# Layer 0 of a two-layer decoder on eight cores: which PSUM banks its jobs use, what stands ahead of the evacuations, and where ten column sums are issued

## The chip, the cores and the metric

The kernel runs on all eight cores of one Trainium2 chip. Each core computes 176 output tokens on its own; the cores exchange nothing. The metric is the device time of one execution on the slowest core, in microseconds (us). A core's engines work in parallel, each through its own instructions in order: TensorE (PE in the rows; PEld is its weight load), VectorE (DVE), ScalarE (ACT), GpSimd (POOL) and SyncE (SP), which issues nearly all DMAs. They wait for each other by semaphores.

## The reference

Two layers (one self layer, one cross layer) over 1024 tokens of width 1024, all in float32. What matters here is layer 0, cut to its shapes:

```
h = rms_norm(x, g0);  z = h @ w_in                    # 1024 -> 1024
y_main = pool_mixer(z[:768], w_pool) * pool_scale      # causal means over 2/4/8/16 tokens, then a small matmul
k, v = rms_norm(mem, gm) @ w_mkv                       # 256 memory tokens, 4 heads of 64
y_mem = softmax(q k^T / 8) v, with q = z[768:]
x = x + rms_norm([y_main, y_mem] @ w_out, g1)
h = rms_norm(x, g2)
x = x + rms_norm((silu(h @ w_gate) * (h @ w_up)) @ w_down, g3)   # inner width 2816
```

Then one shared K/V is projected, and layer 1 (dilated attention, memory attention, the same feed-forward) follows for the core's 176 tokens.

## The kernel before, in words

Activations lie transposed: features on the 128 partitions, tokens along the free axis (1024 tokens in the first projection, 592 from the pooling on, 176 at the end). A float32 product is computed as three passes of a reduced-precision matmul: each operand is cut into a high part (ScalarE copies) and a low part (VectorE subtracts), and `step` (L541 on) issues high x high, high x low, low x high. So each weight tile of 512 KB goes through four hands: SP loads it (L1846), ScalarE writes WH (`weights_hi`, L1018), VectorE writes WL (`weights_lo`, L1367), TensorE uses it.

The work is a list of jobs (`plan_jobs`, L90 on), one per weight tile, in a fixed order: in 6, in 7, in 3, memk 0, memk 1, memv 0, memv 1, in 4, in 5, in 1, in 2, in 0 (the projection of tile m, and the memory's keys and values), then six pool jobs (tiles 3, 4, 5, 2, 0, 1), eight out jobs, then gate and up jobs of the feed-forward. Six weight slots are used in turn: the load of job j waits until job j-6 has finished on TensorE. ScalarE and VectorE split the weights `look(j)` jobs ahead (L230), at the top of their step for job j, that is ahead of what that step does for job j itself.

Each job writes to the PSUM banks that `plan_jobs` names (eight banks, 0 to 7; a pair is two neighbours). A job's matmuls wait (`begin`) until the last job on the same banks has been read (`BANK_FREE`): `read_by["d"]` counts VectorE's reads and `read_by["a"]` ScalarE's.

Three places of layer 0 matter:

The front. The projection jobs give sums in PSUM that VectorE evacuates into ZB (L1630) with a row of reciprocal norms, RS. RS comes out of PSUM by a ScalarE copy (`rows_out`, signalled as `rows_copied` 1), after the memory tensor has come in and has been split. After in 7, VectorE takes the reciprocals of the memory's norms (L1635, L1636), TensorE spreads them over a row (`norm_rows`, L636), and both are wanted for the memory's keys. The keys' evacuation is `keys_out` (KM, L1382). Then the memory attention runs in units of 128 tokens, one stage of each per projection job: scores (L675), maximum (VectorE L1506), exponentials (ScalarE L1114), the sums' reciprocal (`mem_inverse`, L1514), the product with it (`mem_probs`, ScalarE), transposes (L692), values (L703). In between VectorE computes the pooling windows (L1418 on).

The pooling and the output projection. Pool job n is evacuated by ScalarE into HH and by VectorE into HL (`low`, L1355). The first out job needs these tiles one after another (`mixed0`), the last being tile 1, from the last pool job.

The start of the feed-forward. The first four jobs (gate 0, up 0, gate 1, up 1) run together over the eight tiles of h, as these get ready. The mean square of x is summed by column sums: TensorE multiplies 128 columns of SS (the running sum of squares) or of the last square by a column of ones (`norm_cols_of`, L626 and L629, five chunks each, two passes per chunk). They stand ahead of the eighth tile. ScalarE then takes the root once gate 0 is finished, loads the table for silu, VectorE inverts, TensorE spreads the result (L841), ScalarE copies the row to RSTD, and VectorE evacuates gate 0 with it (GT, L1674). The next job, gate 2, uses gate 0's banks.

Of the kernel before, what the change touches and what calls it, by code (L numbers as in the profile page):

```python
# [15 lines left out]
P = 128  # L16
D = 1024
S = 1024
KT = D // P
# [37 lines left out]
MEM_AFTER = 1  # L57
MIX_K = ((0, 1), (0, 1, 2), (1, 2))
# [35 lines left out]
def plan_jobs():  # L94
# [16 lines left out]
    for m in (6, 7) + POOL_IN:  # L111
        if m == POOL_IN[0]:

            add("in", 0, m, KT, (4, 5), "d")
            for m in range(2):
                add("memk", 0, m, KT, pair(2), "d")
            b = pair(2)
            for c in range(2):
                add("memv", 0, c, 4, b, "a" if c else None)
        else:  # L120
            add("in", 0, m, KT, pair(2), "d")
    turn[0] = 0
    for m in POOL_OUT:
        add("pool", 0, m, 3, pair(3), "d")
    turn[0] = 0
    for m in range(KT):
        add("out", 0, m, KT, pair(3), "a")
# [102 lines left out]
def look(j):  # L230

    if j in LAST:
# [10 lines left out]
def build(nc, w_all, x_src, x_tok, x_slots, mem_t, mem_tok, pos, gains, consts, masks, out_t):  # L243
    with ExitStack() as ctx:
# [288 lines left out]
        def _(pe):  # L533
# [87 lines left out]

            def norm_cols_of(norm, chunks, sums, last, added, adds, squared, squares):
# [37 lines left out]
            def mem_score(l, u):  # L660
                n, a, w = mem_units(l)[u]
                q = QM0 if l == 0 else QM1
                if u == 0:
# [6 lines left out]
                    pe.wait_ge(read_by["a"], READ[J["memv", l, 1]][1])  # L670
# [25 lines left out]
            def mem_pv(l, u):  # L696
                n, a, w = mem_units(l)[u]
                pt = PTM0 if l == 0 else PTM1
                pe.wait_ge(m_copied, n + 1)
# [73 lines left out]
            for n, m in enumerate((6, 7) + POOL_IN):  # L773
# [3 lines left out]
                if n == 2:  # L777
                    memory_keys(0, 0)

                    pe.wait_ge(rows_copied, 1)  # L780
# [7 lines left out]
            for n, m in enumerate(POOL_OUT):  # L788
# [4 lines left out]
                if n in (0, 3, 4):  # L793
                    pe.wait_ge(mix_lo, (3, 5, 6)[(0, 3, 4).index(n)])
                ks = MIX_K[m % 3]
# [30 lines left out]
            for i in range(KT):  # L826
                pe.wait_ge(h_lo, i + 1)
                if i == KT - 1:
                    norm_cols_of(N_X0, slots, SS, SQ[1], ss2, NADD, sq2, KT)
                rh, rl = hcut(i)  # L830
                for n, j in enumerate(js):
# [12 lines left out]
                    ins = step(out0(j), wh[:, i, :], wl[:, i, :], rh, rl, i == 0, i == KT - 1)  # L844
# [167 lines left out]
        def _(act):  # L1012
# [173 lines left out]
            for j, o in enumerate(JOBS):  # L1186
# [21 lines left out]
                if (o.kind, o.l) == ("out", 0):  # L1208
# [12 lines left out]
                    if o.i == KT - 1:  # L1221
# [5 lines left out]
                        stream(0, slice(0, NS), 8 * 2, lambda k: HH[:, k, :], sq0, ss0)  # L1227
                        root(N_X0, (0, 5))
# [111 lines left out]
        def _(dve):  # L1340
# [279 lines left out]
            for j, o in enumerate(JOBS):  # L1620
                if (o.kind, o.l) not in (("gate", 1), ("up", 1)) and j not in KEYS_LATE:
                    weights_lo(j + look(j))
                if (o.kind, o.l) == ("in", 0):
                    n = o.i - NMT if o.i >= NMT else POOL_IN.index(o.i)
                    if o.i == 6:
                        dve.wait_ge(rows_copied, N_SRC + 1)
                    if o.i < NMT:
# [5 lines left out]
                    if o.i == 7:  # L1633
                        dve.wait_ge(root_done, N_MEM + 1)
                        V.reciprocal(RCM[:, :], RC[:, 8:10])  # L1635
                        V.reciprocal(RC[:, 8:10], RC[:, 8:10]).then_inc(inv_done, 1)  # L1636
                        for n in range(2):
                            select(n, QM0[:, n, :], ZB[n][:, PAD:])
                if j in POOL_ROUND:
                    n = POOL_ROUND.index(j)  # L1640
                    if n == 1:
                        mem_inverse(0)
# [20 lines left out]
                if (o.kind, o.l, o.i) == ("out", 0, KT - 1):  # L1663
                    keys_out(J["memk", 1, 0])
                    invert(N_Y0, (0, 5))
                    stream(0, N_Y0, Y, slice(0, NS), 8 * 1, 8 * 2)
# [350 lines left out]
```

## Time and profile before

| | |
|---|---|
| Median of three runs | 997.83 us (997.0 to 998.42) |
| The profiled execution's own time | 999.39 us |
| Its span, slowest core (core 5) | 997.6 us; the cores' spans run from 990.2 to 997.6 us |
| Busy share | PE 95%, PEld 91%, DVE 51%, ACT 42%, POOL 6% |
| The chain that ended last, by engine | PE 85%, DVE 5%, ACT 4%, DMA 2%, SP's queue 2%, issue 1%, POOL 1% |
| A high copy of a weight tile (L1018), mean | 1012 ns |
| A low part of a weight tile (L1367), mean | 1190 ns |

The span is one core's time from its first to its last instruction. The chain is followed back from the last instruction, at each step to what released it; what is not on it costs nothing at present. Where a row ends in square brackets, these say how long the engine had been idle before and what ended that idle time. A duration of a matmul includes its way through the array, so that consecutive ones overlap: the pace is read from the starts.

### The profile page before, as it was taken

How to read it: one execution, taken by the hardware profiler on the slowest of the kernel's cores; microseconds unless marked ns; L12 is line 12 of the kernel's file. 1: busy time of each engine (PE TensorE's matmuls, PEld its weight loads, DVE VectorE, ACT ScalarE, POOL GpSimd, SP SyncE). 2: the span in 40 equal slices, each digit the busy share in tenths (PEclk: the TensorE clock that was granted, in tenths of full speed). 3: DMA queues.
4: the chain of work that ended last, by engine and by line, in shares of the span. 5: the costliest groups of instructions: out<-in, count | busy, mean ns of one | idle time of the engine just before them, and what ended most of it. 6: DMA issues, size and time to landing. Idle time of an engine off the chain costs nothing.

```text
span 997.6 us, 15503 instructions; the slowest of 8 cores (990.2 to 997.6 us)
## 1 busy us (share of the span) xinstructions
PE 949.4 (95%) x6594; PEld 905.1 (91%) x6594; DVE 507.9 (51%) x796; ACT 416.8 (42%) x738; POOL 55.3 (6%) x76
## 2 busy tenths in 40 slices
PE   4968999999999999999999999999999998999996
PEld 3767778999899999999999999999967888999996
DVE  4286777329363321233333233457674316888863
ACT  5654456434332222222221122325444456776661
POOL 0000000110000000000000000020024212000001
PEclk9979999999999999999999999999899999999998
DMA  8921004530322222222222222236311225777781
GB/s 264 323 100 58 16 14 130 183 101 27 119 80 71 83 85 85 81 71 82 85 85 82 69 82 64 83 92 207 101 61 52 77 106 149 250 237 244 219 247 37
DMA packets 33575, 114.77 MB, mean 115 GB/s; under 512 B 3851, under 2 KB 5771, under 8 KB 33035
## 3 DMA queue, kind: packets, MB, share of 16 engines
q1 hardware_dynamic: 32211, 111.32, 36.1%
q10 hardware_dynamic: 1296, 2.47, 0.9%
q8 instruction: 52, 0.85, 0.3%
q14 instruction: 16, 0.13, 0.0%
HBM read 113.05 MB, written 0.72 MB: 114 GB/s over the span
## 4 chain that ended last, share of the span: by engine, by line
PE 85%; DVE 5%; ACT 4%; DMA 2%; SPq 2%; issue 1%; POOL 1%; POOLq 0%; DVEq 0%; ACTq 0%
PE PP L552 56%; PE PP L605 10%; PE PP L606 4%; PE PP L590 4%; DMA MR<-in_mem 2%; PE PP L721 1%; SPq L1856 1%; PE PP L750 1%; PE PP L965 1%; PE PP L966 1%; PE PP L967 1%; PE PP L736 1%; SPq L1850 1%; PE PP L692 1%; DVE WL L1367 1%
## 5 line engine op out<-in xcount | busy, mean ns | idle before, releaser
L1367 DVE TENSOR_TENSOR WL<-WR,WH 128x1024 fp32r<-128x1024 f32 (+2 forms) x178 | 210.6, 1190 | 173.0 <-ACT WH L1018 172.4
L552 PE MATMUL PP<-HH,WH 128*128 128x296 f32 (+1 forms) x880 | 200.4, 305 | 3.1 <-DVE GT L1674 2.4
L1018 ACT ACTIVATE WH<-WR 128x1024 fp32r<-128x1024 f32 (+2 forms) x178 | 179.3, 1012 | 51.4 <-DMA WR<-in_w 51.1
L552 PE MATMUL PP<-HH,WL 128*128 128x296 f32 (+1 forms) x880 | 199.2, 303 | 0.0
L552 PE MATMUL PP<-HL,WH 128*128 128x296 f32 (+1 forms) x880 | 199.0, 303 | 0.0
L552 PEld LDWEIGHTS PP<-HH,WH 128*128 128x128 f32 x880 | 145.4, 190 | 5.1 <-DVE WL L1367 2.7
L552 PEld LDWEIGHTS PP<-HL,WH 128*128 128x128 f32 x880 | 145.6, 190 | 0.5
L552 PEld LDWEIGHTS PP<-HH,WL 128*128 128x128 f32 x880 | 145.0, 190 | 0.4
L605 PE MATMUL PP<-H,WH 128*128 128x352 f32 x352 | 98.2, 359 | 2.1 <-DVE H L1355 2.1
L606 PE MATMUL PP<-H,WL 128*128 128x176 f32 x352 | 86.7, 246 | 0.0
L552 PE MATMUL PP<-IL,WH 128*128 128x296 f32 x352 | 76.7, 299 | 0.0
L552 PE MATMUL PP<-IH,WH 128*128 128x296 f32 x352 | 76.6, 299 | 0.0
L552 PE MATMUL PP<-IH,WL 128*128 128x296 f32 x352 | 76.4, 298 | 0.0
L605 PEld LDWEIGHTS PP<-H,WH 128*128 128x128 f32 x352 | 67.1, 191 | 2.3 <-issue 2.3
L606 PEld LDWEIGHTS PP<-H,WL 128*128 128x128 f32 x352 | 68.3, 194 | 0.0
L1780 POOL TENSOR_TENSOR SS<-SS,SQ 128x176 f32<-128x176 f32 (+1 forms) x30 | 28.2, 941 | 641.7 <-ACT SQ L1058 641.7
L1238 ACT ACTIVATE GT<-GT 128x592 f32<-128x592 f32 x22 | 15.4, 698 | 101.0 <-DVE GT L1674 101.0
L552 PEld LDWEIGHTS PP<-IH,WL 128*128 128x128 f32 x352 | 57.3, 188 | 0.0
L552 PEld LDWEIGHTS PP<-IH,WH 128*128 128x128 f32 x352 | 57.2, 188 | 0.0
L552 PEld LDWEIGHTS PP<-IL,WH 128*128 128x128 f32 x352 | 57.1, 188 | 0.0
L1018 ACT ACTIVATE IH<-PRD 128x592 fp32r<-128x592 f32 x22 | 15.4, 699 | 99.8 <-DVE PRD L1677 99.8
L552 PE MATMUL PP<-XH,WH 128*128 128x512 f32 x128 | 41.9, 409 | 13.1 <-DVE XL L1355 13.1
(198 smaller groups left out, 1396.3 us busy)
## 6 DMA issues: line engine op xcount, KB each, us to landing
WR<-in_w SPq DMA_DIRECT2D x172, 512.0 KB, 3.9
WR<-in_w SPq DMA_DIRECT2D x16, 384.0 KB, 3.2
XS<-in_x SPq DMA_DIRECT2D x8, 512.0 KB, 11.8
XT<-in_x_tok SPq DMA_DIRECT2D x8, 512.0 KB, 19.6
X<-in_slots ACTq DMA_DIRECT2D x8, 296.0 KB, 8.1
MR<-in_mem SPq DMA_DIRECT2D x2, 1024.0 KB, 15.4
WR<-in_w SPq DMA_DIRECT2D x6, 192.0 KB, 2.4
MT<-in_mem_tok SPq DMA_DIRECT2D x1, 1024.0 KB, 25.4
```

The source lines that it names most:

```text
L552: ins = MM(o, w, r, start=first and n < len(outs), stop=last and n >= 2 * len(outs))
L590: ins = MM(o, w, right[:, k, :], start=first and i == 0, stop=final and i == len(order) - 1)
L605: MM(o, wh[:, i, :], both, start=first and i == 0, stop=False)
L606: ins = MM(o[:, 0:NQ], wl[:, i, :], right[:, k, 0, :], start=False, stop=end)
L692: ins = nc.tensor.transpose(mem_bank(l)[h // 2][:, tw * i:tw * i + w], pm[0:w, h, P * t:P * (t + 1)], IDENT[0:w, 0:w])
L721: ins = MM(bank(4 + g)[0:QT, 0:w], QF[r, m, QT * t:QT * (t + 1)], KF[m][r, :], start=True, stop=True)
L736: ins = nc.tensor.transpose(b[:, QT * (n % 5):QT * (n % 5 + 1)], SB[u % 2][0:QT, a:a + P], IDENT[0:QT, 0:QT])
L750: ins = MM(bank(PV_BANK[u % 3])[r, QT * g:QT * (g + 1)], VF[0:w, V_BASE[g] + i, DH * j:DH * (j + 1)], PT[u][0:w, V_BASE[g] + i, :], start= ...
L1018: return A(dst, src, ACT.Copy, scale=scale)
L1238: A(g, g, ACT.Silu).then_inc(silued, 1)
L1367: V.tensor_tensor(lo[:, 0:w], raw[:, 0:w], as_f32(hi[:, 0:w]), ALU.subtract).then_inc(w_lo_dve, 1)
L1780: G.tensor_tensor(ss, ss, sq[k % 2], ALU.add).then_inc(added, 1)
```

## The change

It touches layer 0 only.

- Banks (`plan_jobs`): memk 0 goes to bank 7, memk 1 to bank 0, memv to bank 1 (before: 0, 2, 0). The last pool job goes to banks 6 and 7 (before: 4 and 5), and the out jobs begin with banks 4 and 5 (before: 0 and 1). TensorE's waits follow: `rows_copied` 1 ahead of the first key job, the read of memv only ahead of the first values, ScalarE's last copy out of the memory attention (`m_out`) ahead of the last pool job.
- Splits: `look` is one job further for jobs 1 to 3 (in 7, in 3, memk 0). At the end of the output projection, ScalarE and VectorE split two weight tiles (gate 2 and up 2) ahead of the root and of its inversion, where they did it after them.
- Reciprocals: those of the memory's norms stand ahead of the evacuation of in 7, and the first `mem_inverse` ahead of that of in 4.
- Column sums: `source_cols` issues the ten sums singly between the first five matmuls of gate 0's step for the seventh tile (those of SS) and for the eighth tile (those of the last square).

```diff
--- before.py
+++ after.py
@@ -55,6 +55,8 @@
 POOL_IN = (3, 4, 5, 1, 2, 0)
 POOL_OUT = (3, 4, 5, 2, 0, 1)
 MEM_AFTER = 1
+POOL_PAIR = (0, 1, 2, 0, 1, 3)
+OUT_PAIR = (2, 0, 1, 2, 0, 1, 0, 1)
 MIX_K = ((0, 1), (0, 1, 2), (1, 2))
 OUT_ORDER = ((3, 4, 5, 2, 0, 1, 6, 7), (6, 7, 0, 2, 4, 1, 3, 5))
 ROPE_ORDER = (0, 2, 4, 1, 3, 5)
@@ -113,18 +115,18 @@
 
             add("in", 0, m, KT, (4, 5), "d")
             for m in range(2):
-                add("memk", 0, m, KT, pair(2), "d")
-            b = pair(2)
+                add("memk", 0, m, KT, ((7,), (0,))[m], "d")
             for c in range(2):
-                add("memv", 0, c, 4, b, "a" if c else None)
+                add("memv", 0, c, 4, (1,), "a" if c else None)
+            turn[0] = 1
         else:
             add("in", 0, m, KT, pair(2), "d")
-    turn[0] = 0
-    for m in POOL_OUT:
-        add("pool", 0, m, 3, pair(3), "d")
-    turn[0] = 0
+    for n, m in enumerate(POOL_OUT):
+        b = 2 * POOL_PAIR[n]
+        add("pool", 0, m, 3, (b, b + 1), "d")
     for m in range(KT):
-        add("out", 0, m, KT, pair(3), "a")
+        b = 2 * OUT_PAIR[m]
+        add("out", 0, m, KT, (b, b + 1), "a")
     for m in range(2):
         add("memk", 1, m, KT, (4 + m,), "d")
     turn[0] = 0
@@ -229,7 +231,7 @@
 
 def look(j):
 
-    if j in LAST:
+    if j in LAST or 0 < j <= J["memk", 0, 0]:
         return LOOK + 1
     if J["out", 1, 1] <= j < J["out", 1, KT - 1] or JOBS[j].kind == "down" and JOBS[j].l == 1:
         return WIDE_LOOK
@@ -619,6 +621,15 @@
                     ins = MM(COLS[:, c:c + 1], squares[:, a:a + P], ONE, start=True, stop=True)
                 ins.then_inc(cols_done, 1)
 
+            def source_cols(part, i):
+
+                a = P * i
+                if part == 0 and i == 0:
+                    pe.wait_ge(ss2, NADD)
+                if part == 1 and i == 0:
+                    pe.wait_ge(sq2, KT)
+                MM(cols_of(N_X0)[:, i:i + 1], (SS, SQ[1])[part][:, a:a + P], ONE, start=False, stop=False)
+
             def norm_cols_of(norm, chunks, sums, last, added, adds, squared, squares):
                 cols, fresh = cols_of(norm), norm != N_X0
                 pe.wait_ge(added, adds)
@@ -667,7 +678,8 @@
                         pe.wait_ge(q_scaled, 1)
                         pe.wait_ge(q_part, 3)
                     pe.wait_ge(read_by["d"], READ[J["memk", l, 1]][1])
-                    pe.wait_ge(read_by["a"], READ[J["memv", l, 1]][1])
+                    if l:
+                        pe.wait_ge(read_by["a"], READ[J["memv", l, 1]][1])
                 else:
                     pe.wait_ge(m_exp, n)
                 for h in range(4):
@@ -696,6 +708,8 @@
             def mem_pv(l, u):
                 n, a, w = mem_units(l)[u]
                 pt = PTM0 if l == 0 else PTM1
+                if (l, u) == (0, 0):
+                    pe.wait_ge(read_by["a"], READ[J["memv", 0, 1]][1])
                 pe.wait_ge(m_copied, n + 1)
                 for h in range(4):
                     r = slice(DH * (h % 2), DH * (h % 2 + 1))
@@ -775,9 +789,8 @@
                 job(j, [bank(b) for b in JOBS[j].banks], src, range(KT), source_norm[n] if n < 3 else None)
                 slot(j)
                 if n == 2:
+                    pe.wait_ge(rows_copied, 1)
                     memory_keys(0, 0)
-
-                    pe.wait_ge(rows_copied, 1)
                     norm_rows(N_MEM, bank(6), [(8 + c, P * c) for c in range(2)])
                     memory_keys(0, 1)
                     memory_values(0, 0)
@@ -792,6 +805,8 @@
                 wh, wl = weights(j)
                 if n in (0, 3, 4):
                     pe.wait_ge(mix_lo, (3, 5, 6)[(0, 3, 4).index(n)])
+                if POOL_PAIR[n] == 3:
+                    pe.wait_ge(m_out, len(MEM_Q[0]))
                 ks = MIX_K[m % 3]
                 for i, k in enumerate(ks):
                     ins = step(out0(j), wh[:, k, :], wl[:, k, :], [PH[:, 3 * t + k, c] for c in HALF],
@@ -825,8 +840,6 @@
             js = [J[kind, 0, f] for f in range(2) for kind in ("gate", "up")]
             for i in range(KT):
                 pe.wait_ge(h_lo, i + 1)
-                if i == KT - 1:
-                    norm_cols_of(N_X0, slots, SS, SQ[1], ss2, NADD, sq2, KT)
                 rh, rl = hcut(i)
                 for n, j in enumerate(js):
                     if i == 0:
@@ -841,7 +854,9 @@
                             ins = nc.tensor.transpose(dst, RC[0:w, c:c + 1].to_broadcast([w, P]), IDENT[0:w, 0:w])
                         ins.then_inc(rows_done, 1)
                     wh, wl = weights(j)
-                    ins = step(out0(j), wh[:, i, :], wl[:, i, :], rh, rl, i == 0, i == KT - 1)
+                    part = {(KT - 2, 0): 0, (KT - 1, 0): 1}.get((i, n))
+                    ins = step(out0(j), wh[:, i, :], wl[:, i, :], rh, rl, i == 0, i == KT - 1,
+                               None if part is None else lambda c: source_cols(part, c))
                     if i == KT - 1:
                         ins.then_inc(mm_done, 1)
 
@@ -1225,6 +1240,7 @@
                         copy(RSTD[:, :], ROWS[:, 0:NS]).then_inc(y_rows, 1)
                         weights_hi(j + NW)
                         stream(0, slice(0, NS), 8 * 2, lambda k: HH[:, k, :], sq0, ss0)
+                        weights_hi(J["up", 0, 2])
                         root(N_X0, (0, 5))
                         table(SILU)
                         act.wait_ge(rows_done, N_X0 + 1)
@@ -1624,6 +1640,12 @@
                     n = o.i - NMT if o.i >= NMT else POOL_IN.index(o.i)
                     if o.i == 6:
                         dve.wait_ge(rows_copied, N_SRC + 1)
+                    if o.i == 7:
+                        dve.wait_ge(root_done, N_MEM + 1)
+                        V.reciprocal(RCM[:, :], RC[:, 8:10])
+                        V.reciprocal(RC[:, 8:10], RC[:, 8:10]).then_inc(inv_done, 1)
+                    if j == POOL_ROUND[1]:
+                        mem_inverse(0)
                     if o.i < NMT:
                         dve.wait_ge(selected, 2 + n - 1 if n else 2)
                     dve.wait_ge(mm_done, j + 1)
@@ -1631,15 +1653,10 @@
                         .then_inc(read_by["d"], 1)
                     dve.wait_ge(*reader_of(j))
                     if o.i == 7:
-                        dve.wait_ge(root_done, N_MEM + 1)
-                        V.reciprocal(RCM[:, :], RC[:, 8:10])
-                        V.reciprocal(RC[:, 8:10], RC[:, 8:10]).then_inc(inv_done, 1)
                         for n in range(2):
                             select(n, QM0[:, n, :], ZB[n][:, PAD:])
                 if j in POOL_ROUND:
                     n = POOL_ROUND.index(j)
-                    if n == 1:
-                        mem_inverse(0)
                     if 0 < n < len(MEM_Q[0]):
                         mem_score(0, n)
                     windows(n)
@@ -1664,6 +1681,7 @@
                     keys_out(J["memk", 1, 0])
                     invert(N_Y0, (0, 5))
                     stream(0, N_Y0, Y, slice(0, NS), 8 * 1, 8 * 2)
+                    weights_lo(J["up", 0, 2])
                     invert(N_X0, (0, 5))
                 if o.kind in ("gate", "up") and o.l == 0:
                     g, prd, ps = GT[o.i % 2][:, :], PRD[o.i % 2][:, :], prod0(j)
```

## Rows read from the trace of the kernel before

**Rows 1.** Chain that ended last, core 5: start us, length us, what
```profile
73.95 0.12 PE PP L653
...
76.46 11.35 PE PP L552 x48
...
262.36 407.83 PE PP L552 x2976
```

**Rows 2.** Timeline of TensorE, front: start us, us, engine, line, operation, out<-in, count, [idle before]
```profile
53.40 0.36 PE L552 MATMUL PP<-MH,WH 128*128 128x256 f32 x1 [4.14 <-issue]
...
58.70 0.40 PE L636 MATMUL PP<-CN,RC 128*128 128x128 f32 x2 [0.69 <-DVE RC L1636]
...
66.30 0.55 PE L653 MATMUL PP<-WH,MH 128*128 128x256 f32 x1 [4.35 <-DVE KM L1382]
...
91.13 1.81 PE L692 MATMUL PP<-CN,PM 128*128 128x128 f32 x8 [2.27 <-ACT PM L1018]
```

**Rows 3.** Timeline of VectorE, the same stretch
```profile
52.08 1.22 DVE L1630 TENSOR_TENSOR ZB<-PP,RS 128x1024 f32<-128x1024 f32 x1
...
55.93 1.22 DVE L1367 TENSOR_TENSOR WL<-WR,WH 128x1024 fp32r<-128x1024 f32 x1 [2.63 <-ACT WH L1018]
...
69.80 1.23 DVE L1418 TENSOR_TENSOR TS<-ZB 128x1024 f32<-128x1024 f32 x1
...
83.04 1.23 DVE L1367 TENSOR_TENSOR WL<-WR,WH 128x1024 fp32r<-128x1024 f32 x1 [2.95 <-ACT WH L1018]
87.91 1.22 DVE L1630 TENSOR_TENSOR ZB<-PP,RS 128x1024 f32<-128x1024 f32 x1 [3.64 <-PE PP L552]
```

**Rows 4.** Timeline of ScalarE, the copy that gives RS
```profile
48.96 1.01 ACT L1018 ACTIVATE RS<-PP 128x1024 f32<-128x1024 f32 x1
```

**Rows 5.** Weight tiles, 26.8 to 28 us: the two load issues and their landing
```profile
L1846 SPq DMA_DIRECT2D WR<-in_w x2: 784/3036/5287, 26.1 to 26.9; - x2
...
DMA to landing us min/median/max: 25.1/25.4/25.6
```

**Rows 6.** Timeline of TensorE, last pool job and first out job
```profile
162.48 0.51 PE L552 MATMUL PP<-PH,WH 128*128 128x296 f32 x2 [1.98 <-DVE HL L1355]
...
166.54 0.44 PE L552 MATMUL PP<-HH,WH 128*128 128x296 f32 x2
```

**Rows 7.** Timeline of VectorE, the same stretch
```profile
161.51 0.83 DVE L1355 SCALAR_TENSOR_TENSOR HL<-PP,GN,HH 128x592 fp32r<-128x592 f32 x1
...
166.00 1.22 DVE L1367 TENSOR_TENSOR WL<-WR,WH 128x1024 fp32r<-128x1024 f32 x1
167.53 0.83 DVE L1355 SCALAR_TENSOR_TENSOR HL<-PP,GN,HH 128x592 fp32r<-128x592 f32 x1 [0.30 <-ACT HH L1018]
```

**Rows 8.** Timeline of TensorE, start of the feed-forward
```profile
253.72 1.17 PE L626 MATMUL PP<-CN,SS 128*128 128x1 f32 x10
...
259.48 0.44 PE L552 MATMUL PP<-HH,WL 128*128 128x296 f32 x2
262.36 0.83 PE L552 MATMUL PP<-HH,WH 128*128 128x296 f32 x2 [2.44 <-DVE GT L1674]
...
265.45 0.44 PE L552 MATMUL PP<-HH,WH 128*128 128x296 f32 x2
```

**Rows 9.** Timeline of VectorE, the same stretch
```profile
260.30 1.23 DVE L1367 TENSOR_TENSOR WL<-WR,WH 128x1024 fp32r<-128x1024 f32 x1 [2.85 <-ACT WH L1018]
261.45 0.77 DVE L1674 TENSOR_TENSOR GT<-PP,RSTD 128x592 f32<-128x592 f32 x1
```

**Rows 10.** Timeline of ScalarE, the same stretch
```profile
258.54 0.79 ACT L1018 ACTIVATE RSTD<-PP 128x256 f32<-128x256 f32 x3
```

**Rows 11.** Timeline of TensorE, column sums between the key matmuls of layer 1
```profile
709.10 0.28 PE L912 MATMUL PP<-CN,SS 128*128 128x1 f32 x2
...
709.48 0.50 PE L912 MATMUL PP<-CN,SS 128*128 128x1 f32 x4
...
712.65 0.85 PE L912 MATMUL PP<-CN,SQ 128*128 128x1 f32 x4
```

## The prediction

> **What bounds the kernel now.** I read the chain that ended last, then TensorE's own waits in it, then the timelines of VectorE and ScalarE around each of these waits. TensorE holds 85% of the chain, and from 262.36 us on one unbroken run of 2976 matmuls fills 407.83 us of it [rows 1], a pace of 407.83 / 2976 = 0.137 us each. So what the change saves ahead of 262 us should come out of the total one for one, provided that the loads follow; they are released by finished jobs and so move along. Ahead of it TensorE has five pauses that the change can touch. It waits 4.14 us before memk 0, 0.69 before the memory's row, 4.35 before memv and 2.27 before the first transposes [rows 2]; 1.98 before the last pool job [rows 6]; 2.44 before gate 2 [rows 8]. After some pauses matmuls run at half pace (1.2 for 2.4 GHz): the six pairs from 262.36 to 265.45 take 3.09 us where 12 x 0.137 = 1.64 would do [rows 1, 8], so the pause there costs 2.44 and 1.45 more; the 18 matmuls of the last pool job take 166.54 - 162.48 = 4.06 for 2.47, a loss of 1.59 [rows 6].
>
> **The front.** Before, memk 0 needs bank 0, free when in 6 is evacuated at 52.08 + 1.22 = 53.30 [rows 3]; memv needs bank 0 again, free only after KM, which stands on VectorE behind the evacuations of in 7 and in 3, the selections and three splits. After, memk 0 needs RS, copied by 48.96 + 1.01 = 49.97 [rows 4], and starts 53.40 - 50.0 = 3.4 us earlier. That alone gains nothing: `norm_rows` stands next on TensorE and needs the reciprocals. These now come ahead of the evacuation of in 7 (-1.2 us), but `look` puts one more split ahead of them (+1.14, a start-to-start of such a split), so they end about where they did, and the row's transposes stay at some 58.6 for 58.70 [rows 2]. TensorE idles longer there (about 53 to 58.6).
>
> From there memk 1 and memv run without a further wait: their banks wait for in 6 alone. 72 matmuls at 0.12 [rows 1] are 8.6 us; allow 2.1 for a start at half pace, as memv has it before (from 66.30 [rows 2] to in 4 at 76.46 [rows 1] are 10.2 us; without some 2.2 for ScalarE's copy of VM and the scores, 8.0 for 48 matmuls where 5.8 would do), and they end near 69.6. The scores (1.1) no longer wait for VM, only for KM of memk 1 and the selections. VectorE does the same operations in another order between 55.93 and 69.80 [rows 3], so these are ready near 67.6, as now. in 4 then starts at 70.7 for 76.46 and, at 11.35 us [rows 1], ends at 82.0, 5.8 us earlier.
>
> Not all of that comes through. VectorE's windows still start at 69.80, and behind them stand selection, maximum, ScalarE's exponentials and a split that starts at 83.04 [rows 3] and ends at 84.2. Only then can the first `mem_inverse` run; before, it ran after the evacuation of in 4, at 87.91 + 1.24 = 89.15 [rows 3]. The transposes follow by the same 2.0 us of ScalarE's product: from 91.13 [rows 2] to 91.13 - (89.15 - 84.2) = 86.2. in 5 starts 4.9 us earlier, the pause ahead of it is about as long as now, and VectorE's chain for the next job (evacuation at 84.3 for 87.91) is done just before in 5 ends. **A gain of 4.9 us.** What is late next is VectorE's split and reciprocal, with 2.2 us to spare on TensorE (82.0 against 84.2). If TensorE stayed at half pace through memk 1 and memv, in 4 would end at 58.6 + 72 x 0.24 + 1.1 + 11.4 = 88.4, the next scores at 89.5, and 1.6 us would be left; without the lag of VectorE it would be 5.8. I take 4.9.
>
> The further `look` puts waits for a weight load ahead of evacuations on ScalarE and VectorE. The load of memv 1 was issued at 26.9 and landed 25.6 later, at 52.5 [rows 5]; ScalarE's split of it would start at 55.9, as VectorE's preceding split shows [rows 3]. So there are 3.4 us to spare. SP's order of loads doesn't change, and POOL has nothing in this stretch. The values' wait for VM falls two jobs later and costs nothing.
>
> **Pooling and output.** The last pool job waits for VectorE's HL of tile 5, 161.51 + 0.83 [rows 7]. On banks 6 and 7 it waits for the last copy out of the memory attention, which ScalarE makes before the pool jobs end, so it follows the fifth at 162.48 - 1.98 - 0.13 = 160.4 and takes 2.47: to 162.8, with no half pace. The first out job, on banks 4 and 5, needs that HL, ready at 162.3, and starts at 162.8. Its sixth step needs HL of tile 1. VectorE runs without a gap into the split at 166.00 [rows 7], so this HL moves only by the 0.30 it waited: 167.2 to 168.0. TensorE reaches that step at 162.8 + 30 x 0.137 = 166.9, waits 1.2 us, and ends the job at 168.1 + 18 x 0.137 = 170.6. Before, it ended at 166.54 + 48 x 0.137 = 173.1 [rows 6]. **A gain of 2.5 us**; 1.0 if the pause of 1.2 brings half pace (1.5, as above), 3.7 if it didn't exist.
>
> **Start of the feed-forward.** RSTD is ready at 258.54 + 0.79 = 259.33 [rows 10], but VectorE evacuates gate 0 only at 261.45, behind a split that waits for ScalarE [rows 9]. With both splits done in the idle stretch ahead of the root, the evacuation starts at 259.35, ends at 260.13, and gate 2 starts at 260.3 for 262.36. TensorE ends the eighth tile's step at 259.48 + 0.4 = 259.9 [rows 8]. It idles 0.4 in place of 2.44, so the half pace should go as well: 2.06 + 1.45 = **3.5 us**; 2.1 if half pace comes anyway. The two splits cost 2 x 1.14 of VectorE, hidden while TensorE works off two tiles' steps; uncovered, they would delay the inversion by at most 2.3.
>
> The column sums move from a block (ten passes in 1.17 with its tail [rows 8], twice, so 2.1 us) to ten gaps. Their root still waits for all of them and for gate 0, so only their price counts. The nearest row is the same thing between key matmuls of 352 columns: from the sum at 709.10 to the next at 709.48 [rows 11] are 0.38 for one sum and one matmul; the matmul alone would be 352/296 x 0.137 = 0.163, so a sum costs 0.22, and ten 2.2. I take 0.1 us lost; between 2.1 gained (all hidden) and 2.2 lost (half pace throughout).
>
> The Trainium skill (TensorE: Matmul & The Clock Gate, "What happens when you issue a matmul") says that the engine pulls weight loads ahead of running matmuls; by that alone ten single sums would hide theirs and some 2 us would be gained here, 985 in all. The measured 0.22 for a sum that stands between two matmuls speaks against it.
>
> **Sum:** 4.9 + 2.5 + 3.5 - 0.1 = 10.8 us. The profiled execution took 999.39 us (span 997.6 and 1.8 around it), 1.6 above the median of the runs shown. 999.39 - 10.8 = 988.6; against the median, 997.83 - 10.8 = 987.0.
>
> **The rivals.** (a) *Half pace takes back a part.* Around 712 us TensorE fell to half pace with no pause before it, amid single column sums between matmuls: four passes take 0.85 for 0.50 [rows 11]. If that happens over the seventh and eighth tile, or after the 1.2 us pause in the first out job, each costs about 1.5: 10.8 - 3 = 7.8, so 990.0. Against it: here 48 full matmuls surround ten sums. The Trainium skill (the same page, "A second HAM failure mode: psum-queue depth-cycling") describes a clock that swings when a matmul stream is often interrupted briefly; by it this rival would be the rule; the row of 712 us agrees, none shows it with ten sums. (b) *The front is held up*: half pace through memk 1 and memv leaves 1.6 of 4.9, total 7.5, 990.3. Against it: before, memv was back at full pace within 5 us of its pause. (c) *The sums are hidden*: 2.1 more, 985.0. (d) *Late weights, slower than before.* At the front the DMA queues are full, and the split of memv 1 now stands ahead of the memory's reciprocals. A landing later than 55.9 delays the rest one for one; the gain is used up if it lands 3.4 + 10.8 = 14.2 us after 52.5, and at 17 us the kernel takes 997.83 + 2.8 = 1000.6. The landings in the row differ by 0.5, which speaks against it. (e) *No change*: the chain through VectorE sets the front, and the other two gains are given back to loads in the feed-forward: within 2 us of 997.8. Against it: ScalarE's wait for loads isn't what ended TensorE's pauses.
>
> **How the numbers follow.** The forecast, 987.0 us, 0.6; its own range 985.5 to 988.7, from other pauses and rounding. (a) 0.2, (b) 0.06, (c) 0.05, (d) 0.05, (e) 0.04. The range 984.8 to 991.2 holds the forecast, (a), (b) and (c); (d) and (e) are left out. A measurement of this kernel tells about 0.2%, 2 us, from no change. Faster by more 0.91, within 0.04, slower 0.05.
>
> **What would show it.** Right: in 4 starts 5 to 6 us earlier and in 5 about 5; memk 0 runs from 50 us with a longer pause behind it; the last pool job follows without a pause at full pace, and a pause near 1.2 stands inside the first out job; gate 2 starts within 0.5 us of the eighth tile's end; the long run of matmuls keeps its length. Wrong: transposes of the first unit still near 91; half-pace matmuls after the column sums; gaps ahead of in 4 that end in a weight load; a run behind 262 us longer than 408.

## The result and the profile after

The kernel after takes 987.43 us in the median of five runs (986.46 to 988.35 without the longest), for 997.83 before: the ratio is 0.988, with a 95% interval of 0.984 to 0.993. The prediction said 987.0, so total and sign came out, and most terms with them. One cause in it was wrong, though, and the experiments found a larger reserve in the front than it saw. Its profiled execution took 987.17 us (span 985.4 on core 4). The granted clock is the share of TensorE's full clock that the profile records. In some runs of either kernel two or more cores are held at a lower mean of it (the fifth run took 1046.4 us so and is not in the ratio), so below I compare stages, and spans only of cores with a mean clock of 0.975 or more.

The stages are read as landmarks: starts on the timelines, counted from the start of ScalarE's split of the memory tensor (which hangs on a load alone), median of the eight cores of one profiled execution. N_Y0 and N_X0 below are the norms whose squares TensorE adds up by column sums behind the output projection and at the start of the feed-forward.

| Landmark, after minus before | us | forecast |
|---|---|---|
| in 4 starts on TensorE | -6.3 | -5.8 |
| First transposes of the memory attention | -5.1 | -4.9 |
| First pool job | -5.1 | -4.9 |
| First out job evacuated | -7.6 | -7.4 |
| Product of gate 0 (GT) | -9.8 | -9.4 |
| Column sums behind the last layer 0 down job | -11.2 | -10.8 |

TensorE of the kernel after, core 4: start us, us, engine, line, operation, out<-in, count, [idle before].

```profile
55.36 0.69 PE L647 MATMUL PP<-CN,RC 128*128 128x128 f32 x2 [4.29 <-DVE RC L1646]
...
66.63 0.73 PE L554 MATMUL PP<-XH,WH 128*128 128x512 f32 x2
...
83.00 1.97 PE L704 MATMUL PP<-CN,PM 128*128 128x128 f32 x8 [2.90 <-ACT PM L1033]
84.62 1.20 PE L554 MATMUL PP<-XH,WH 128*128 128x512 f32 x2
85.62 1.05 PE L554 MATMUL PP<-XL,WH 128*128 128x512 f32 x2
...
89.02 0.63 PE L554 MATMUL PP<-XH,WL 128*128 128x512 f32 x2
...
161.18 0.54 PE L554 MATMUL PP<-HH,WH 128*128 128x296 f32 x2 [0.84 <-DVE HL L1371]
...
241.24 0.28 PE L631 MATMUL PP<-CN,SS 128*128 128x1 f32 x2
241.38 0.38 PE L554 MATMUL PP<-HH,WH 128*128 128x296 f32 x1
241.59 0.28 PE L631 MATMUL PP<-CN,SS 128*128 128x1 f32 x2
...
251.01 0.52 PE L554 MATMUL PP<-HH,WH 128*128 128x296 f32 x2 [0.42 <-DVE GT L1692]
```

The pauses of 4.14 and 4.35 us at the memory's keys and values [rows 2] have become one of 4.29 at the memory's row, and in 4 starts at 66.63. Ahead of the first transposes TensorE still waits, 2.90 us. Behind that wait in 5 runs at half pace until 89.02 (1.05 a pair, then 0.63). The pause ahead of the last pool job [rows 6] is gone, and 0.84 us is left inside the first out job. From one column sum to the next are 0.36 us. At gate 2 the wait is 0.42 for 2.44, and full pace follows [rows 8].

VectorE of the same core, front:

```profile
66.68 1.22 DVE L1434 TENSOR_TENSOR TS<-ZB 128x1024 f32<-128x1024 f32 x1
...
79.89 1.23 DVE L1383 TENSOR_TENSOR WL<-WR,WH 128x1024 fp32r<-128x1024 f32 x1 [2.95 <-ACT WH L1033]
81.03 0.17 DVE L1530 RECIPROCAL MST<-MST 128x4 f32<-128x4 f32 x1
81.12 1.20 DVE L1652 TENSOR_TENSOR ZB<-PP,RS 128x1024 f32<-128x1024 f32 x1
```

From the start of the windows to that of the split are 13.21 us, as before (13.24 [rows 3]): this piece did not change. What changed is behind it: the reciprocal follows the split at once.

The page's busy times, its shares of the chain that ended last, and that chain's long run:

```profile
PE 946.0 (96%) x6594; PEld 901.0 (91%) x6594; DVE 507.7 (52%) x796; ACT 416.7 (42%) x738; POOL 55.3 (6%) x76
...
PE 83%; DVE 6%; ACT 4%; DMA 2%; SPq 2%; issue 1%; POOL 1%; POOLq 0%; DVEq 0%; ACTq 0%
```

```profile
251.01 406.45 PE PP L554 x2976
```

The instructions are as many as before and the busy shares nearly the same: work has moved, none has gone. The run is the same 2976 matmuls as in [rows 1], 1.38 us shorter.

### The profile page after: what moved, and what is told of

It is laid out like the page before. It is cut to its first block, busy times and chain, and to the rows that moved or that the text cites. A ratio compares the mean times of both kernels' runs of the same rounds, so it can differ in the third digit from the quotient of the medians.

```text
span 985.4 us, 15503 instructions; the slowest of 8 cores (978.6 to 985.4 us)
## 1 busy us (share of the span) xinstructions
PE 946.0 (96%) x6594; PEld 901.0 (91%) x6594; DVE 507.7 (52%) x796; ACT 416.7 (42%) x738; POOL 55.3 (6%) x76
## 4 chain that ended last, share of the span: by engine, by line
PE 83%; DVE 6%; ACT 4%; DMA 2%; SPq 2%; issue 1%; POOL 1%; POOLq 0%; DVEq 0%; ACTq 0%
PE PP L554 55%; PE PP L607 10%; PE PP L608 4%; PE PP L592 4%; DMA MR<-in_mem 2%; PE PP L735 1%; DVE WL L1383 1%; SPq L1874 1%; PE PP L980 1%; PE PP L981 1%; PE PP L982 1%; PE PP L764 1%; PE PP L750 1%; PE PP L704 1%; ACT WH L1033 1%
## 6 DMA issues: line engine op xcount, KB each, us to landing
XS<-in_x SPq DMA_DIRECT2D x8, 512.0 KB, 10.8
```

## The experiments

**Each part alone.** Three kernels take one part each onto the kernel before. The diffs here and below are excerpts, the main lines of each edit.

```diff
 e_front: memk/memv banks and waits, look, reciprocals, mem_inverse
+            add("memk", 0, m, KT, ((7,), (0,))[m], "d")
+            add("memv", 0, c, 4, (1,), "a" if c else None)
 e_out: the PSUM pairs and the wait for m_out
+POOL_PAIR = (0, 1, 2, 0, 1, 3)
+OUT_PAIR = (2, 0, 1, 2, 0, 1, 0, 1)
 e_ffn: the two earlier splits and the sums between matmuls
+            weights_hi(J["up", 0, 2])
+            weights_lo(J["up", 0, 2])
+            None if part is None else lambda c: source_cols(part, c)
```

> The kernel before with the front of the change alone (layer 0's memory keys and values in PSUM banks 7, 0 and 1, the waits, the splits one deeper, the two reciprocals and mem_inverse ahead of the evacuations); pool, output projection and feed-forward as before. Theory A, the three stages add up: in 4 starts 6.3 us earlier against the start of the memory tensor's split, the first transposes 5.1 earlier and the pool jobs 5.1 earlier, and all of it reaches the end: 997.8 - 5.1 = 992.7 us. Rival B, the parts need each other: a front that ends earlier meets the pool's and output jobs' banks as they were, and part is given back there: the first evacuation of out under 4 us earlier, 994 us or more. Rival C, the time comes from the later stages alone: within 0.5 us of before.

> The kernel before with only the other PSUM pairs of the pool and output jobs and the wait for the memory outputs ahead of the pool job on pair 3. Theory A: the pool jobs start as in before, the first output job's evacuation comes 2.5 us earlier, since what is left of the pause in it is the wait for HL of tile 1 (about 1.2 us): 997.8 - 2.5 = 995.3 us. Rival B: without the earlier front the memory outputs are late, the new wait stops TensorE ahead of the last pool job, and under 1 us is gained: 997 us.

> The kernel before with only the earlier splits of gate 2 and up 2 and the column sums of N_X0 between the last matmuls. Theory A: the first gate product (GT) starts 2.2 us earlier against the last output job, and the half pace after it, 1.45 us, is gone: 997.8 - 3.65 = 994.2 us. Rival B: the pause goes and the half pace stays, or comes with the interleaved sums: 997.8 - 2.2 = 995.6 us.

| Shift against before, us | Pool jobs | First out evacuated | GT | Last sums of layer 0 | Ratio, 95% interval |
|---|---|---|---|---|---|
| Front alone | -5.1 | -5.3 | -5.6 | -7.2 | 0.9925 (0.991 to 0.994) |
| Out alone | 0.0 | -2.3 | -2.3 | -3.8 | 0.996 (0.994 to 0.997) |
| Feed-forward alone | 0.1 | 0.1 | -1.9 | -3.4 | 0.9945 (0.993 to 0.996) |
| Sum of the three | -5.0 | -7.5 | -9.8 | -14.4 | |
| All three (after) | -5.1 | -7.6 | -9.8 | -11.2 | 0.988 (0.984 to 0.993) |

The stages add up to the gate product: theory A holds for all three there, and the rivals fall. Behind it the sum is 3.2 us too large: by these medians each part alone saved some 1.5 us between the gate product and the last sums. That is the size of the half pace of [rows 8], which seven of the eight cores had in the kernel before, three of eight in each of front alone and out alone, and none in feed-forward alone. The first two had not touched the feed-forward, and their pause at gate 2 was still 2.44 us on most cores. So the half pace does not simply follow the pause.

**What takes the clock down.** Two kernels separate the pause from the block of sums, starting from the kernel after.

```diff
 e_late: the pause back, the sums spread
-                        weights_hi(J["up", 0, 2])
-                    weights_lo(J["up", 0, 2])
 e_block: the pause gone, the sums in a block
+                if i == KT - 1:
+                    norm_cols_of(N_X0, slots, SS, SQ[1], ss2, NADD, sq2, KT)
```

> The kernel after without the earlier splits of gate 2 and up 2; the column sums stay between the matmuls. Theory A (as predicted): the pause of 2.06 us ahead of up 0's product comes back, and the half pace behind it, 1.45 us, since the pause is what brings it: spans 3.5 us above after's. Theory B (from the runs so far: with the same pause of 2.44 us five of eight cores of the kernel with only the other PSUM pairs had no half pace behind it): the half pace belongs to the moment at which the pause falls, not to the pause: 2.1 us above after's on most cores, 3.5 on some. Theory C: it was the block of short matmuls (the sums) that brought the half pace: 2.1 on all cores.

> The kernel after, but the ten column sums of N_X0 stand again in one block ahead of the last chunk's matmuls (norm_cols_of at i == KT - 1, as in before); the early splits stay. Theory A, a column sum costs its weight load wherever it stands (0.22 us each): within 0.3 us of the kernel after, 987.4 +- 0.4, full pace after the gate product, and the first gate product within 0.4 us of after's place. Rival B, the block takes the clock down: half pace behind it, +1.45 us, 988.9. Rival C, sums between matmuls are hidden by them: the block is 2.1 us slower, 989.5.

TensorE of e_late, core 0:

```profile
248.76 0.44 PE L554 MATMUL PP<-HH,WL 128*128 128x296 f32 x2
251.62 0.52 PE L554 MATMUL PP<-HH,WH 128*128 128x296 f32 x2 [2.43 <-DVE GT L1690]
251.97 0.44 PE L554 MATMUL PP<-HL,WH 128*128 128x296 f32 x2
252.25 0.44 PE L554 MATMUL PP<-HH,WL 128*128 128x296 f32 x2
```

TensorE of e_block, core 3:

```profile
246.97 1.17 PE L628 MATMUL PP<-CN,SS 128*128 128x1 f32 x10
248.00 1.25 PE L631 MATMUL PP<-CN,SQ 128*128 128x1 f32 x10
249.12 0.52 PE L554 MATMUL PP<-HH,WH 128*128 128x296 f32 x2
...
250.30 0.70 PE L554 MATMUL PP<-HL,WH 128*128 128x296 f32 x2
...
253.77 0.43 PE L554 MATMUL PP<-HH,WH 128*128 128x296 f32 x2
```

With the sums spread, 2.43 us of idle time are followed by full pace (0.44 a pair), on all eight cores of e_late. With the sums in a block, half pace (0.70 a pair) comes 1.2 us behind the block (249.12 to 250.30) with no pause between. I counted such pairs from the last tiles of the step to 12 us behind the gate product: with the block 16 cores of 32 had them (7 of 8 in the kernel before, 3 of 8 in each of front alone, out alone and e_block), the granted clock of those 10 or 11 us falling to 0.83 to 0.86; with the sums spread none of 80 did (after twice, feed-forward alone, e_late, e_early, e_poolsplit, e_oldbanks, and e_inv0, e_split_mid and e_split_last below). Theory A of e_late falls, and for this stage C holds. Theory A of e_block holds for five cores, B for three; its spans (980.0 in the median of 28) are as far below before's (992.5) as after's are on another chip (982.3 against 994.4), so the block costs too little in the mean to be seen there.

The place of the half pace says more. On nine of the 16 cores it comes behind the block and ahead of the pause or with none, as on core 1 of the kernel before, which is back at full pace behind its pause:

```profile
253.58 1.25 PE L629 MATMUL PP<-CN,SQ 128*128 128x1 f32 x10
254.70 0.74 PE L552 MATMUL PP<-HH,WH 128*128 128x296 f32 x2
255.23 0.69 PE L552 MATMUL PP<-HL,WH 128*128 128x296 f32 x2
...
262.49 0.51 PE L552 MATMUL PP<-HH,WH 128*128 128x296 f32 x2 [2.18 <-DVE GT L1674]
262.84 0.43 PE L552 MATMUL PP<-HL,WH 128*128 128x296 f32 x2
```

On the other seven, core 5 of [rows 8] among them, it begins only behind the pause, some 6 us after the end of the block. So the block by itself can bring it, and the pause by itself did not on eight cores; whether the pause has a share where both stand together is not shown. Why half of the cores escape is open too: the same program differs from core to core.

Nor is it enough to take the sums out of a block. Between the key matmuls of layer 1 they stand mostly two at a time, four passes between two matmuls, and there all 16 cores of the two executions of after fall to half pace without a pause, as in [rows 11]. TensorE of after, core 2:

```profile
697.38 0.50 PE L927 MATMUL PP<-CN,SQ 128*128 128x1 f32 x4
697.74 0.54 PE L554 MATMUL PP<-HH,WL 128*128 128x352 f32 x1
698.08 0.49 PE L554 MATMUL PP<-HH,WH 128*128 128x352 f32 x1
698.37 0.49 PE L554 MATMUL PP<-HL,WH 128*128 128x352 f32 x1
```

The spans of e_late lie 3.6 us above those of the kernel after beside it (985.9 against 982.3), as theory A said, but for another reason: 2.0 for the pause (39.08 for 37.07 from the sums of N_Y0 to the gate product), and 1.5 right behind the last sums of layer 0. From these to the end, the cores of after's second execution took 321.0 us, all eight of them, and five of e_late's six cores at full clock 322.5. These sums stand in a block too: over the 10 us from their start the granted clock was 0.83 on six of eight cores of e_late, 1.00 on all eight of after's second execution, and 0.83 on four of its first, which took 324.8 to 325.2 to the end where the other four took 320.9 or 321.0. No edit touches this block. So the end can move by up to 4 us more or less than layer 0 does, and e_late's 1.5 here is no effect of its pause that these runs show.

**VectorE's order at the front.** The kernel after, each with one thing changed; e_inv0 and e_early move the same two lines one way and the other.

```diff
 e_inv0: mem_inverse(0) behind the evacuation of in 4
-                    if j == POOL_ROUND[1]:
-                        mem_inverse(0)
 e_early: ahead of the split of its job, and on ScalarE:
+                if j == POOL_ROUND[1]:
+                    mem_probs(0)
                 if (o.kind, o.l) != ("up", 1):
                     weights_hi(j + look(j))
 e_oldbanks: memory keys and values on the projections' pairs
-                add("memk", 0, m, KT, ((7,), (0,))[m], "d")
+                add("memk", 0, m, KT, pair(2), "d")
```

> The kernel after with mem_inverse(0) again behind the evacuation of in 4, as in the kernel before. Theory A: the scaling of the probabilities and the first transposes come one evacuation later, 1.2 us (the row of ZB), and the pool jobs too: spans 1.2 above after's. Rival B: VectorE's later chain sets the pool jobs: the transposes 1.2 later, the pool jobs 0 to 0.3 later.

> The kernel after with layer 0's memory keys and values again on the pairs of banks that the projections use; reciprocals, mem_inverse, splits and everything later as in after. Theory A (the prediction's: VectorE's chain decides the front and TensorE has 2.2 us to spare): in 4 starts about 5.8 us later than in after, the first transposes and the pool jobs only 5.8 - 2.2 = 3.6 later: spans 3.6 above after's. Rival B, without the banks nothing of the front is left: pool jobs 5.1 later, as in the kernel before. Rival C, the banks are not what matters, and mem_inverse is (2.05 us of the pool jobs' 5.1 in the run without its move): pool jobs at most 3.0 later, and in 4 less than 4 later.

> The kernel after, with mem_inverse(0) on VectorE ahead of the weight split of its job and the scaling of the first memory probabilities on ScalarE ahead of the weight copy of its job. Theory A, the order of VectorE sets the front: the first transposes come 1.2 to 2.0 us earlier (the split of 1.23 us and the wait of TensorE for the scaled probabilities, 2.9 us, in which it falls), and the pool jobs come as much earlier; spans 1.2 to 2.0 below after's, and up to 1.5 more where the half pace in in 5 goes too. Rival B, windows(0) and the mean of the pooled rows set the front and not the memory probabilities: the transposes come earlier, the pool jobs don't: within 0.3 us of after. Rival C, the weights split later stop TensorE instead: up to 1.2 slower.

| Shift against after, us | in 4 | First transposes | Second transposes | Pool jobs |
|---|---|---|---|---|
| after, second execution | 0.4 | 0.1 | -0.6 | -0.6 |
| e_inv0 | -0.1 | 1.4 | 2.1 | 2.1 |
| e_oldbanks | 6.3 | 2.7 | 1.2 | 1.2 |
| e_early | 0.3 | -2.1 | -1.1 | 0.4 |
| e_split_mid (below) | 0.5 | -2.0 | -3.6 | -3.6 |
| e_split_last (below) | 0.5 | -1.7 | -3.3 | -3.3 |

The second execution of after was to repeat the first within 0.3 us. It did for the first transposes (0.1) and nearly for in 4 (0.4); its pool jobs are 0.6 earlier, since in 5 had half pace on four cores instead of eight. So a shift of 0.6 behind in 5 is within what one program does.

The move of one reciprocal is worth 2.1 us of the front's 5.1: 1.4 by VectorE's order, theory A's evacuation of 1.2, and 0.7 in in 5, whose half pace differs from core to core (from the first to the second transposes 15.6 to 16.9 us in e_inv0, 15.7 to 17.1 in after). Without the new banks in 4 is 6.3 us later, the transposes 2.7, the pool jobs only 1.2. No theory had that: A holds for in 4 but has the pool jobs at 3.6, B at 5.1, and C, right in the pool jobs, has in 4 at less than 4. The 3.6 us from in 4's shift to that of the transposes are TensorE's slack, for which the prediction had 2.2; the rest comes back because in 5 then runs at full pace. From the first to the second transposes are 14.3 us at full pace and 15.9 at half pace for a while: 14.3 on all eight cores of e_oldbanks, where the wait ahead of them is 0.23 us, and on none of the first execution of after (2.90).

e_early shows what stands behind. VectorE, then ScalarE, core 0:

```profile
78.86 0.18 DVE L1530 RECIPROCAL MST<-MST 128x4 f32<-128x4 f32 x1 [2.00 <-ACT PM L1129]
81.76 1.23 DVE L1383 TENSOR_TENSOR WL<-WR,WH 128x1024 fp32r<-128x1024 f32 x1 [2.72 <-ACT WH L1033]
82.90 1.22 DVE L1652 TENSOR_TENSOR ZB<-PP,RS 128x1024 f32<-128x1024 f32 x1
```

```profile
79.07 1.70 ACT L1033 ACTIVATE PM<-PM,MST 128x256 f32<-128x256 f32 x4 [0.24 <-DVE MST L1530]
80.68 1.04 ACT L1033 ACTIVATE WH<-WR 128x1024 fp32r<-128x1024 f32 x1
```

The transposes come 2.1 us earlier, as theory A says, but the scaling now stands ahead of ScalarE's weight copy; VectorE's split waits 2.72 us for it, and the evacuation of in 4 stands behind the split. Everything that hangs on in 4's windows is late by that, and the gain is gone: the pool jobs come 0.4 later. That is near rival B's outcome, but no theory had this wait in it: the split needs the copy, and both had been moved past each other.

**The pool jobs' split, and a faster version.** e_poolsplit splits one weight less ahead at the last pool job. e_split_mid adds to it the order of e_early with VectorE's split behind the evacuation and the second maximum; e_split_last has it behind windows(1).

```diff
 e_poolsplit
+    if j == J["pool", 0, POOL_OUT[-1]]:
+        return LOOK - 1
 e_split_mid, on VectorE
+                if j == POOL_ROUND[1]:
+                    mem_inverse(0)
-                if (o.kind, o.l) not in (("gate", 1), ("up", 1)) and j not in KEYS_LATE:
+                elif (o.kind, o.l) not in (("gate", 1), ("up", 1)) and j not in KEYS_LATE:
                     weights_lo(j + look(j))
...
                         mem_score(0, n)
+                    if n == 1:
+                        weights_lo(j + look(j))
                     windows(n)
```

> The kernel after, but VectorE and ScalarE split one weight less ahead at the last pool job, so that the low part HL of tile 1 is made ahead of that split of 1.23 us. Theory A, the wait for HL (0.84 us idle of TensorE in the first output job) goes: spans 0.8 below after's. Rival B, the split that is put off is itself needed next and stops TensorE in the second output job: within 0.3 of after's. Rival C: HL is late because of ScalarE's HH before it, not for the split: within 0.3 of after's, with HL's place unchanged.

> The kernel after with the order for the last pool job that puts one weight split off, mem_inverse(0) and the scaling of the first probabilities ahead (as in the run of that alone), and VectorE's weight split of that job moved from ahead of the evacuation of in 4 to behind the maximum of the second score tile, ahead of windows(1). Theory A, the earlier attempt failed because ScalarE's weight copy came 1.7 us later and VectorE's split and the evacuation of in 4 waited for it: now the evacuation doesn't wait, windows(1) starts 0.9 us earlier than in the kernel after (against the start of the memory tensor's split), the first transposes are 2.0 earlier, the pool jobs 0.9 earlier, out 1.07 earlier still: spans about 2.0 below after's. Rival B, TensorE is the bound from in 5 to the pool jobs and keeps only what the half pace there leaves: the pool jobs 2.0 earlier, spans 3.1 below. Rival C, ScalarE's selection and scaling, and not the split, end last: pool jobs within 0.3 of after's, spans 1.0 below.

> As the run before, but the weight split stands behind windows(1). Theory A: VectorE's windows(1) starts up to 2.1 us earlier than in the kernel after, and the pool jobs come 2.0 earlier, as TensorE's first transposes do: spans about 3.1 below after's. Rival B: the split is then in front of the pooled sums of in 4 and delays them by 1.2: as the run before, spans 2.0 below after's, or less.

e_poolsplit brings the first out job's evacuation 1.1 us forward and keeps that to the last sums of layer 0 (-1.1); its spans are 981.4 for 982.3. The wait for HL is gone: theory A.

VectorE of e_split_mid, core 4:

```profile
77.82 0.18 DVE L1532 RECIPROCAL MST<-MST 128x4 f32<-128x4 f32 x1 [2.00 <-ACT PM L1131]
77.91 1.21 DVE L1654 TENSOR_TENSOR ZB<-PP,RS 128x1024 f32<-128x1024 f32 x1
79.16 1.22 DVE L1524 TENSOR_REDUCE MST<-PP 128x4 f32<-128x1024 f32 x1
80.42 0.17 DVE L1525 TENSOR_SCALAR MST<-MST 128x4 f32<-128x4 f32 x1
80.72 1.22 DVE L1385 TENSOR_TENSOR WL<-WR,WH 128x1024 fp32r<-128x1024 f32 x1
```

The evacuation and the maximum now fill the time in which VectorE waited for ScalarE's copy. Pool jobs come 3.6 us earlier, out is evacuated 4.7 earlier, the last sums of layer 0 come 3.9 earlier (3.4 against after's second execution). That is rival B's mechanism with more than its 2.0: 2.0 from the transposes and 1.6 from the half pace in in 5, gone on all eight cores (14.3 us). Theory A's 0.9 falls. e_split_last adds nothing to it. The ratio of e_split_mid to the kernel before is 0.986 (0.9845 to 0.9875), 992.6 for 1006.57 us on one chip; after's own two ratios are 0.988 (0.984 to 0.993) and 0.987 (0.983 to 0.992). So it beats the kernel before for certain, and the kernel after by the landmarks of layer 0; the times, taken on different chips, don't tell the two apart.

## Why the prediction was right, and where it was not

- *The run of 2976 matmuls passes every gain on.* It does: 406.45 us for 407.83, the difference being half pace inside it. What lies behind layer 0 isn't constant, however: 320.9 to 325.2 us by core, which no term of the sum held. (The prediction counts five pauses ahead of the run and lists six.)
- *Front, 4.9.* Measured 5.1. That VectorE's reciprocal behind the split decides, and not in 4, is shown by e_oldbanks and e_inv0. Two sizes were off. TensorE's slack is 3.6 for 2.2. And in 5's half pace, which the prediction left out on both sides, hides part of what each edit does: banks and order overlap, 1.2 and 2.1 us when taken away singly.
- *The memory's row stays where it was.* On the cores read it comes 12.7 us after the landmark (55.36 - 42.63) for 13.0 before. Behind it memk 1 ran at half pace for 2.5 us only, within the 2.1 us of loss allowed for. Rival (b) didn't happen.
- *Pooling and output, 2.5.* Measured 2.5 (2.3 alone). The pause inside the first out job was put at 1.2 and is 0.84; the rival of half pace behind it didn't come.
- *Feed-forward, 3.5.* Measured 3.7, by a step that failed. The 2.06 us of the pause are right: 2.01 came back when the splits were undone. "It idles 0.4 in place of 2.44, so the half pace should go as well" is not: e_late idles 2.43 and has none. Where the sums were spread the half pace was gone on all 80 cores, with the pause or without it.
- *Column sums, -0.1.* As a price for the sums alone this is right: 0.36 from sum to sum less 0.137 for the matmul is 0.22, so ten cost 2.2, as much as the block. On the two cores of e_block that kept full pace throughout, the gate product comes 37.06 and 37.07 us after the sums of N_Y0, and 37.04 to 37.08 in after's second execution. As the whole worth of the edit it is wrong, since it also carries the 1.45 us that the prediction gave to the pause. The two errors cancel, and the total hid them.
- *Rival (c), the sums hidden,* didn't come: they cost 0.22 us each. The Trainium skill (TensorE: Matmul & The Clock Gate, "What happens when you issue a matmul") says that weight loads are pulled ahead of running matmuls. The trace agrees: the load of a sum starts at 241.11, while the matmul from 241.10 runs. But a sum is two passes, each with a load of its own, and these loads start 0.11 to 0.14 us apart; the load of the second pass and that of the next matmul have little but one-column passes to run beside. Weight loads (PEld) of after, core 4:

```profile
240.97 0.19 PEld L554 LDWEIGHTS PP<-HH,WH 128*128 128x128 f32 x1
241.11 0.32 PEld L631 LDWEIGHTS PP<-CN,SS 128*128 128x128 f32 x2
241.35 0.19 PEld L554 LDWEIGHTS PP<-HH,WH 128*128 128x128 f32 x1
241.46 0.33 PEld L631 LDWEIGHTS PP<-CN,SS 128*128 128x128 f32 x2
```

- *Rival (a), half pace among the sums,* didn't come either. The Trainium skill (the same page, "A second HAM failure mode: psum-queue depth-cycling") tells of a clock that swings where brief idle moments keep interrupting the matmuls. Over the seventh and eighth tile the trace went the other way: interrupted by one sum at a time, the stream stayed at a granted clock of 1.00; interrupted by ten sums in a row, it fell on half of the cores. The row of 712 us [rows 11] still agrees: there two sums at a time interrupt the stream, and it falls in after too.
- *Rivals (d) and (e)* didn't occur: no pause of TensorE in these stretches of after ends in a load.

## What to carry to other kernels

When a pause and half pace stand side by side, look at all cores before giving one as the cause of the other, and undo each alone: here the pause and the block of sums stood within 9 us of each other, and without the block the pause brought no half pace. An operation that is moved ahead on one engine must be followed to the operations that it pushes back on the other; e_early lost its whole gain to a copy 1.7 us later, and moving the split that waited for it as well gave 3.6. Parts that add up stage by stage need not add up at the end, if each is measured against the same loss, here a half pace that comes and goes by core.

## What the runs showed of the hardware

- Half pace depends on the core and the execution. The kernel after, with the same program and nearly the same wait (2.74 and 2.90 us in the rows read), had it behind the first transposes on eight cores of eight in one execution and on four in another.
- The sums of N_Y0 and the last sums of layer 0, which still stand in a block, do the same in the kernel after: behind the former the granted clock was 0.55 from 215 to 218 us on core 4, 1.00 on core 2. Spreading them was not tried; layer 1's sums suggest that it would matter how many passes stand between two matmuls.
- Two cores of e_late, 4 and 5, fell to a granted clock of 0.81 near 257 us, without a pause, and stayed there until about 415 us, the other six staying at full clock. TensorE's windows of e_late, core 4 and then core 6 (us, busy times, granted clock, DMA share, GB/s):

```profile
260.00:300.00 40.00, 40.00 (x265) 40.00 (x265) 23.77 (x29) 14.08 (x18) 0.00 (x0) 0.81 0.24 80
```

```profile
260.00:300.00 40.00, 40.00 (x296) 40.00 (x295) 24.67 (x31) 14.45 (x18) 0.00 (x0) 1.00 0.26 85
```

  In these 40 us core 4 has 265 matmuls and core 6 296: a tenth fewer, for a clock lower by a fifth. A matmul of 296 columns starts every 0.152 us for 0.136. Other executions show the same level on other pairs of cores, between 700 and 860 us in those of front alone, out alone and feed-forward alone (on two cores of front alone from some 810 to 970), and it is what lengthened their slowest cores. The Trainium skill (TensorE: Matmul & The Clock Gate, "Seeing it yourself") describes a peak-current limit at 13/16 of the clock, 0.8125, which takes a whole die while three or more of its cores run dense matmuls. The level agrees; the extent does not: all eight cores run the same matmuls here, and two of them are held.
